# Windowed attention with the softmax divisor applied to outputs instead of probabilities, and turnings two tiles behind the scores

## The chip, the cores and the metric

One core of a Trainium2 chip runs the whole program. The metric is the device time of one execution in microseconds (us); the kernel before was run three times, and the median stands. Apart from that, one execution was profiled, and every row below is from its trace. Engines: PE is TensorE, DVE is VectorE, ACT is ScalarE, POOL is GpSimd, SP issues DMAs. PEld is TensorE's weight load.

## What is computed

The program is two layers of a mixed network. The change lies in one part, windowed attention of the second network's first layer: 1024 tokens in 8 tiles of 128, 8 query heads of 64 over 2 key/value heads (4 query heads each), local keys from the tile itself and its two neighbours, 256 context keys, and a learned sink score per head that joins the softmax but has no value.

```python
def window_attn(q, k, v, kc, vc, sink):
    ...
    s_loc = jnp.einsum('bnqgrd,bnkgd->bngrqk', qb, kw).astype(jnp.float32) * scale
    s_loc = jnp.where(valid[None, :, None, None], s_loc, -jnp.inf)
    s_ctx = jnp.einsum('bnqgrd,bcgd->bngrqc', qb, kc).astype(jnp.float32) * scale
    ...
    p = jax.nn.softmax(jnp.concatenate([s_loc, s_ctx, s_sink], axis=-1), axis=-1).astype(v.dtype)
    out = (jnp.einsum('bngrqk,bnkgd->bnqgrd', p[..., :w3], vw)
           + jnp.einsum('bngrqc,bcgd->bnqgrd', p[..., w3:w3 + nctx], vc))
    return out.reshape(bsz, n, ATTN_HEADS * ATTN_DIM)
```

The softmax is exponentials divided by their sum. The division can be made on the probabilities (5 blocks of 128 keys for each query and head) or on the outputs (64 numbers for each query and head): the result is the same up to rounding.

## The kernel before, in words

`stage_attn` (from L4235) is one stage of the program: its engines start together behind a barrier and end in one. In it each engine has its own instruction stream, in program order, and the streams meet only in semaphores. P is 128, NT is 8 tiles, GH is 4 heads for each of the two key/value groups g, and NPH = 5 is the number of steps x of a tile. A tile of 128 queries has five blocks of 128 keys (four for the first and the last tile, which have one neighbour): up to three local ones, then two of context.

All streams but POOL's are written around the same outer loop over n, from 0 to NT + LAG - 1, with an inner loop over the five steps x:

- PE, `scores(n, x)` (L4275 to L4297): step 0 makes the scores of the second context block for all heads (L4296), steps 1 to 4 those of one head of each group (two heads) against the local keys (L4288) and the first context block (L4291). Scores alternate between two pairs of PSUM banks, and each waits until the step two before it has been evicted.
- ACT, `context(n)` (L4427) evicts the scores of step 0 into the tile's score buffer Sc. DVE, `local(n, h)` evicts those of steps 1 to 4 with scale and mask (L4358) and takes the row maxima (L4364); `maxima(n)` (L4369 to L4371) joins the sink and negates.
- ACT, `exps` (L4418) makes the exponentials of tile n - 1 in place in Sc, two heads in each of steps 1 to 4, with the row sums beside them; L4420 makes the sink's.
- DVE, `sums(n - 1)` (L4376, L4377), behind `maxima(n)`: adds the sink's exponential and takes the reciprocal.
- POOL (L4396) multiplies the exponentials of a tile by the reciprocals, head by head, in place. This is the only work of POOL in the stage.
- PE, `turn(z)` (L4310): the probabilities of one key block of tile n - LAG are transposed for all eight heads, eight 128x128 turnings into a ring of three banks (ps4 to ps6, `tbank`), four to a bank. z counts the (tile, key block) pairs. The first one of a tile waits for POOL's semaphore s_p. ACT, `copies(z)` (L4406) evicts the two banks to PT.
- PE, `values(z - 1)` (L4320), behind `turn(z)`: values times the turned probabilities of the block before, summed over the blocks of a tile in bank ps7, with the 64 output columns of each group on its own half of the partitions. ACT, `outputs` (L4410), copies the finished tile into MB (its tensor is hA in the rows) in step 1 of the pass after, behind that step's copies, and the next tile's first `values` waits for it.

LAG is 3: while the scores of tile n are made, the exponentials of n - 1 are made, tile n - 2 is with POOL, and tile n - 3 is turned and multiplied by the values. There are four score buffers (NB), and a buffer is used again when all turnings of tile n - 4 are done.

ACT's order in one pass is thus: context(n); exponentials 0, 1 of tile n - 1 and copies of a block and, in step 1, the outputs; then exponentials and copies in steps 2, 3 and 4. The stage after it is the mLSTM's, which begins behind the barrier.

Of the kernel before, what the change touches and what calls it, by code (L numbers as in the profile page):

```python
# [10 lines left out]
ALU = mybir.AluOpType  # L11
ACT = mybir.ActivationFunctionType
AX = mybir.AxisListType

P = 128
SEQ = 1024
D = 1024
NT = SEQ // P
# [4216 lines left out]
def stage_attn(nc, C, A, S, MB):  # L4235
# [3 lines left out]
    GH = 4  # L4239
    NPH = GH + 1  # L4240
    NB = 4
    LAG = 3
    D_ = AT_D
    with Stage(nc, "attn") as st:
        madd = st.sb("madd", [P, LOC + P])
# [1 line left out]
        Sc = [st.sb(f"Sc{i}", [P, 2, GH, KW]) for i in range(NB)]  # L4247
        PT = [st.sb(f"PT{i}", [P, 2, GH * P]) for i in range(4)]
        mx, nmx, ls, es, rd = ([st.sb(f"{x}{i}", [P, 2 * GH]) for i in range(NB)] for x in ("mx", "nmx", "ls", "es", "rd"))
        s_sk, s_sc, s_el, s_ec, s_m, s_mh, s_rd, s_e, s_v, s_p, s_tr, s_cp, s_pv, s_po = (  # L4250
            st.sem(x) for x in ("sink", "scores", "evloc", "evctx", "max", "headmax", "recip", "exp", "dve", "p", "turned", "copied", "pv", "out"))
        block = st.block()
        scale = D_ ** -0.5

# [8 lines left out]
        zs = [(n, x) for n in range(NT) for x in range(len(keys(n)))]  # L4263
        z_of = {nx: z for z, nx in enumerate(zs)}
        z_end = [z_of[(n, len(keys(n)) - 1)] + 1 for n in range(NT)]
        tbank = lambda z, g: C.ps[4 + (2 * z + g) % 3]

        @block.sync
        def _(eng):
# [2 lines left out]
        @block.tensor  # L4272
        def _(eng):
            def scores(n, x):
                y = NPH * n + x  # L4275
                if y >= 2:
                    n2, x2 = divmod(y - 2, NPH)
                    if x2 == 0:
                        eng.wait_ge(s_ec, n2 + 1)
                    else:  # L4280
                        eng.wait_ge(s_el, GH * n2 + x2)
                bank = [C.ps[2 * (y % 2) + g] for g in range(2)]
                qs = slice(n * P, (n + 1) * P)
                at, lo, nb = *blocks(n)[0], len(blocks(n))
                row = [slice(D_ * g, D_ * (g + 1)) for g in range(2)]
                if x:
                    for g in range(2):
                        eng.matmul(bank[g][:, at * P:(at + nb) * P], S.bq[row[g], x - 1, qs], S.bk[row[g], lo * P:(lo + nb) * P],  # L4288
                                   start=True, stop=True, tile_position=(D_ * g, 0))
                    for g in range(2):  # L4290
                        ins = eng.matmul(bank[g][:, LOC:], S.bq[row[g], x - 1, qs], S.kc[row[g], 0:P],  # L4291
                                         start=True, stop=True, tile_position=(D_ * g, 0))
                else:
                    for h in range(GH):
                        for g in range(2):
                            ins = eng.matmul(bank[g][:, h * P:(h + 1) * P], S.bq[row[g], h, qs], S.kc[row[g], P:],  # L4296
                                             start=True, stop=True, tile_position=(D_ * g, 0))  # L4297
                ins.then_inc(s_sc, 1)

            def turn(z):  # L4300
                n, x = zs[z]
                kb = keys(n)[x][0]
                if x == 0:
                    eng.wait_ge(s_p, n + 1)
                for g in range(2):
                    w = 2 * z + g
                    if w >= 3:
                        eng.wait_ge(s_cp, w - 2)
                    for h in range(GH):
                        ins = eng.transpose(tbank(z, g)[:, h * P:(h + 1) * P], Sc[n % NB][:, g, h, kb * P:(kb + 1) * P], C.ident[:, :])  # L4310
                    ins.then_inc(s_tr, 1)

            def values(z):
                n, x = zs[z]
                eng.wait_ge(s_cp, 2 * z + 2)
                if x == 0 and n:
                    eng.wait_ge(s_po, n)
                for g in range(2):
                    cs = slice(D_ * g, D_ * (g + 1))
                    ins = eng.matmul(C.ps[7][cs, :], S.bv[:, keys(n)[x][1], cs], PT[z % 4][:, g, :],  # L4320
                                     start=(x == 0), stop=(z + 1 == z_end[n]), tile_position=(0, D_ * g))
                ins.then_inc(s_pv, 1)

            for n in range(NT + LAG):
                for x in range(NPH):
                    if n < NT:
                        scores(n, x)
                    z = z_of.get((n - LAG, x))
                    if z is not None:
                        turn(z)  # L4330
                        if z:
                            values(z - 1)
            values(len(zs) - 1)

        @block.vector
        def _(eng):
            step = Steps(eng, s_v)

            step(eng.memset(madd[:, :], 0.0))
            step(eng.tensor_scalar(madd[:, 0:P], C.up_incl[:, :], 1.0, 1e30, ALU.subtract, ALU.mult))  # L4340
            step(eng.tensor_scalar(madd[:, 2 * P:LOC], C.low_incl[:, :], 1.0, 1e30, ALU.subtract, ALU.mult))
            eng.wait_ge(s_sk, 16)

            def local(n, h):
                q = n % NB
                at, nb = blocks(n)[0][0], len(blocks(n))
                lo = at * P
                ranges = [(lo, LOC + P)] if at + nb == 3 else [(lo, (at + nb) * P), (LOC, LOC + P)]
                if h == 0:
                    if n >= NB:  # L4350
                        eng.wait_ge(s_tr, 2 * z_end[n - NB])
                        eng.wait_ge(s_p, n - NB + 1)
                    if at + nb < 3:
                        eng.memset(Sc[q][:, :, :, (at + nb) * P:LOC], -1e30)
                eng.wait_ge(s_sc, NPH * n + h + 2)
                for g in range(2):
                    for c, e in ranges:
                        ins = eng.scalar_tensor_tensor(Sc[q][:, g, h, c:e], C.ps[2 * ((NPH * n + h + 1) % 2) + g][:, c:e], scale,  # L4358
                                                       madd[:, c:e], ALU.mult, ALU.add)
                ins.then_inc(s_el, 1)  # L4360
                if h == 0:
                    eng.wait_ge(s_ec, n + 1)
                eng.wait_ge(s_el, GH * n + h + 1)
                eng.tensor_reduce(mx[q][:, :].rearrange("p (g h) -> p g h", g=2)[:, :, h], Sc[q][:, :, h, lo:], AX.X, ALU.max).then_inc(s_mh, 1)  # L4364

            def maxima(n):
                q = n % NB
                eng.wait_ge(s_mh, GH * (n + 1))
                step(eng.tensor_tensor(mx[q][:, :], mx[q][:, :], sink[:, :], ALU.max))  # L4369
                step(eng.tensor_tensor(es[q][:, :], sink[:, :], mx[q][:, :], ALU.subtract))  # L4370
                eng.tensor_scalar(nmx[q][:, :], mx[q][:, :], -1.0, None, ALU.mult).then_inc(s_m, 1)  # L4371

            def sums(n):
                q = n % NB
                eng.wait_ge(s_e, n + 1)
                step(eng.tensor_tensor(ls[q][:, :], ls[q][:, :], es[q][:, :], ALU.add))  # L4376
                eng.reciprocal(rd[q][:, :], ls[q][:, :]).then_inc(s_rd, 1)  # L4377

            for n in range(NT + 1):
                for h in range(GH):  # L4380
                    if n < NT:
                        local(n, h)
                if n < NT:
                    maxima(n)
                if n:
                    sums(n - 1)

        @block.gpsimd
        def _(eng):
            for n in range(NT):  # L4390
                q, lo = n % NB, blocks(n)[0][0] * P
                eng.wait_ge(s_rd, n + 1)
                for g in range(2):
                    for h in range(GH):
                        i = GH * g + h
                        ins = eng.tensor_scalar(Sc[q][:, g, h, lo:], Sc[q][:, g, h, lo:], rd[q][:, i:i + 1], None, ALU.mult)  # L4396
                ins.then_inc(s_p, 1)

        @block.scalar
        def _(eng):  # L4400
            def copies(z):
                for g in range(2):
                    eng.wait_ge(s_tr, 2 * z + g + 1)
                    if g == 0 and z >= 4:
                        eng.wait_ge(s_pv, z - 3)
                    eng.activation(PT[z % 4][:, g, :], tbank(z, g)[:, :], ACT.Copy).then_inc(s_cp, 1)  # L4406

            def outputs(n):
                eng.wait_ge(s_pv, z_end[n])
# [11 lines left out]

            def context(n):
                if n >= NB:
                    eng.wait_ge(s_tr, 2 * z_end[n - NB])
                eng.wait_ge(s_sc, NPH * n + 1)
                for g in range(2):
                    ins = eng.activation(Sc[n % NB][:, g, :, LOC + P:], C.ps[2 * ((NPH * n) % 2) + g][:, :]  # L4427
# [3 lines left out]
            for n in range(NT + LAG):  # L4431
                for x in range(NPH):
# [5 lines left out]
                    if z is not None:  # L4438
                        copies(z)
                        if x == 1 and n > LAG:  # L4440
                            outputs(n - LAG - 1)
            outputs(NT - 1)


# [138 lines left out]
```

## Time and profile before

| | |
|---|---|
| median of 3 runs | 4540.08 us (4534.22 to 4540.29) |
| profiled execution, its own time | 4536.73 us |
| its span, first to last instruction | 4535.0 us |
| mean granted TensorE clock | 0.948 of full |
| stage_attn in the trace | about 1887 to 2049 us from the span's start |
| busy in the span: PE, DVE, ACT, POOL | 4070.3, 2801.5, 1056.3, 660.4 us |

Times in the rows are microseconds from the first instruction of the span, "mean ns" is the mean duration of one instruction, and the number behind "idle before" or in square brackets is how long the engine stood idle just ahead of the instruction, with what released it. The own time of the profiled execution is 1.7 us over its span.

### The profile page before, as it was taken

The numbers are of one execution on the slowest core, as the hardware profiler recorded it, in microseconds if no ns is written. First come the engines' busy times: TensorE is split into PE (matmuls) and PEld (weight loads), VectorE is DVE, ScalarE is ACT, GpSimd is POOL, SyncE is SP. The second block draws the span as 40 slices with busy tenths as digits, with TensorE's granted clock in tenths as the row PEclk, the third lists the DMA queues.
The fourth block names the chain that finished last, engine by engine and source line by source line (L and its number), as shares of the span: only waits on it lengthen the run. The fifth ranks groups of instructions, "written<-read, shape, count | busy, mean of one in ns | idle before, by whom it ended". The sixth has DMA issues, their size and how long they took to land. (4 is left out here: it accounts for less than half of the span.)

```text
span 4535.0 us, 42063 instructions
## 1 busy us (share of the span) xinstructions
PE 4070.3 (90%) x14786; PEld 1972.1 (43%) x14786; DVE 2801.5 (62%) x4383; ACT 1056.3 (23%) x2005; POOL 660.4 (15%) x497
## 2 busy tenths in 40 slices
PE   8999998997889899886849999988999994999996
PEld 3444444693444454446423333334354541333332
DVE  3555554544667417655767777755646476778775
ACT  3334452244010311273121111112210112111111
POOL 1010110200000002293102222210000000222220
PEclk9999999998999999898969999999999996999998
DMA  5122225547537221107239999962012105999995
GB/s 116 45 65 70 65 68 162 159 125 251 149 102 241 71 51 58 42 1 217 58 137 333 346 337 329 331 226 72 12 51 72 51 36 200 331 330 331 338 345 201
DMA packets 495132, 739.91 MB, mean 163 GB/s; under 512 B 131094, under 2 KB 237430, under 8 KB 494968
## 3 DMA queue, kind: packets, MB, share of 16 engines
q1 hardware_dynamic: 471752, 694.28, 44.4%
q0 software_dynamic: 10016, 36.18, 3.0%
q10 hardware_dynamic: 13200, 7.34, 0.6%
q8 instruction: 93, 1.52, 0.1%
q14 instruction: 71, 0.58, 0.0%
HBM read 660.65 MB, written 77.06 MB: 163 GB/s over the span
## 5 line engine op out<-in xcount | busy, mean ns | idle before, releaser
L507 PE MATMUL ps<-hT,pr_w 128*128 128x512 f32 x1344 | 590.7, 597 | 5.1 <-issue 3.8
L507 PEld LDWEIGHTS ps<-hT,pr_w 128*128 128x128 f32 x1344 | 255.2, 192 | 321.3 <-issue 318.4
L2742 PE MATMUL ps<-X,moe_hT 128*128 128x512 f32 x512 | 224.1, 596 | 0.0
L2742 PE MATMUL ps<-moe_wd,moe_hT 128*128 128x512 f32 x512 | 222.4, 592 | 0.0
L2847 DVE TENSOR_TENSOR ffn_w12g<-ffn_w12g,ffn_w11g 128x1024 f32<-128x1024 f32 x64 | 78.2, 1222 | 158.4 <-DMA ffn_w11u<-in_moe_w_up 158.4
L2742 PEld LDWEIGHTS ps<-X,moe_hT 128*128 128x128 f32 x512 | 96.6, 191 | 115.9 <-issue 115.9
L2742 PEld LDWEIGHTS ps<-moe_wd,moe_hT 128*128 128x128 f32 x512 | 96.0, 190 | 114.8 <-issue 114.8
L2354 DVE TENSOR_TENSOR X<-X,ps 128x512 f32<-128x512 f32 x192 | 118.2, 681 | 35.4 <-PE ps L2303 34.2
L2723 PE MATMUL ps<-ffn_w22g,moe_xg 128*64 128x512 f32 x256 | 122.2, 612 | 18.8 <-POOL moe_xg L2686 17.5
L2681 POOL TENSOR_TENSOR moe_xg<-moe_xT 128x256 f32<-128x256 f32 x16 | 77.4, 4839 | 387.0 <-ACT moe_xT L2803 387.0
L2077 PE MATMUL ps<-ple_w,mix 128*128 128x512 f32 x256 | 121.1, 629 | 6.0 <-DMA ple_w<-in_ple_w_gate 6.0
L4396 POOL TENSOR_SCALAR attn_Sc<-attn_Sc,attn_rd 128x640 f32<-128x640 f32 (+1 forms) x64 | 116.7, 1848 | 56.0 <-DVE attn_rd L4377 56.0
L2478 POOL MEMSET route_wr<- 128x256 f32 x2 | 0.6, 311 | 849.3 <-POOLq L78 849.3
L2723 PE MATMUL ps<-ffn_w22u,moe_xg 128*64 128x512 f32 x256 | 122.6, 614 | 0.0
L887 DVE TENSOR_SCALAR pr_cv<-pr_raw,pr_gw 128x1024 f32<-128x1024 f32 x24 | 20.0, 833 | 163.3 <-ACT pr_raw L673 163.1
L2723 PE MATMUL ps<-ffn_w21u,moe_xT 128*64 128x512 f32 x256 | 115.1, 592 | 0.0
L2723 PE MATMUL ps<-ffn_w11u,moe_xg 128*64 128x512 f32 x256 | 115.1, 592 | 0.0
L2723 PE MATMUL ps<-ffn_w12u,moe_xg 128*64 128x512 f32 x256 | 115.1, 592 | 0.0
L2723 PE MATMUL ps<-ffn_w12g,moe_xg 128*64 128x512 f32 x256 | 115.1, 592 | 0.0
L2723 PE MATMUL ps<-ffn_w11g,moe_xg 128*64 128x512 f32 x256 | 115.1, 592 | 0.0
L2723 PE MATMUL ps<-ffn_w21g,moe_xT 128*64 128x512 f32 x256 | 115.1, 592 | 0.0
L473 POOL TENSOR_TENSOR pr_QQ<-pr_lr,pr_cA 128x512 f32<-128x512 f32 x8 | 11.3, 1413 | 584.6 <-PE ps L603 517.1
(805 smaller groups left out, 8903.4 us busy)
## 6 DMA issues: line engine op xcount, KB each, us to landing
moe_wd<-in_moe_w_down SPq DMA_DIRECT2D x32, 2048.0 KB, 16.8
X<-in_moe_w_down SPq DMA_DIRECT2D x32, 2048.0 KB, 18.4
ffn_w12g<-in_moe_w_gate SPq DMA_DIRECT2D x32, 1024.0 KB, 8.5
ffn_w12u<-in_moe_w_up SPq DMA_DIRECT2D x32, 1024.0 KB, 11.9
ffn_w21g<-in_moe_w_gate SPq DMA_DIRECT2D x32, 1024.0 KB, 12.7
ffn_w21u<-in_moe_w_up SPq DMA_DIRECT2D x32, 1024.0 KB, 14.1
ffn_w11g<-in_moe_w_gate SPq DMA_DIRECT2D x60, 512.0 KB, 10.8
ffn_w11u<-in_moe_w_up SPq DMA_DIRECT2D x60, 512.0 KB, 12.2
```

The lines of the kernel that those rows point to most:

```text
L473: tts = lambda o_, a, b, op: step(eng.tensor_tensor(o_, a, b, op))
L507: ins = eng.matmul(C.ps[r % NRING][:, :], w[:, (n // 2) % NW, k, (n % 2) * P:(n % 2 + 1) * P], HT[:, k, half * BANK:(half + 1) * BANK], st ...
L887: step(eng.tensor_scalar(out, r[:, 0:SEQ], wt[:, 0:1], None, ALU.mult))
L2077: ins = eng.matmul(C.ps[(u % nq) * ns + i][:, :], LT[:, k, t * P:(t + 1) * P], ws[i][:, c % ws[i].shape[1], k, :], start=(k == 0), stop=(k ...
L2354: eng.tensor_tensor(h, h, bank(p, t), ALU.add if sg > 0 else ALU.subtract).then_inc(s_acc, 1)
L2478: eng.memset(wr[:, :, :], 0.0).then_inc(s_z, 1)
L2681: eng.tensor_tensor(xs[:, 0, :, :], x21, x22, ALU.add).then_inc(s_S, 1)
L2723: ins = eng.matmul(C.ps[bank][TH * m:TH * (m + 1), :], left(x, q, k), rows(b, m, q, k), start=(k == 0), stop=(k == QK - 1), tile_position= ...
L2742: ins = eng.matmul(C.ps[6 + half][:, :], hT[:, QK * h + k, :], down(q, h)[:, k, half * BANK:(half + 1) * BANK], start=(h == 1 and k == 0), ...
L2847: eng.tensor_tensor(piece(out, m, q, c), piece(a, m, q, c), piece(b, m, q, c), ALU.subtract).then_inc(s_T, 1)
L4396: ins = eng.tensor_scalar(Sc[q][:, g, h, lo:], Sc[q][:, g, h, lo:], rd[q][:, i:i + 1], None, ALU.mult)
```

## The change

The division moves from the probabilities to the outputs, and LAG becomes 2.

- POOL's scaling of Sc is gone. The turnings now take the bare exponentials and wait for them alone (s_e, from ACT).
- POOL's `widened(n)` spreads the 8 reciprocals of each token over 512 columns (4 head pairs x 2 groups x 64) in one of two buffers `wide`.
- PE's `shares(n)`, behind the last turnings of a tile, multiplies the four 128x128 pieces of `wide` by the identity, which turns them so that tokens lie along the columns as they do in the outputs. It takes a place in the ring of three banks, so ring positions are counted anew (`ring_at`, `share_at`).
- ACT's `shares(n)`, behind the copies of the tile's last block (and behind the exponentials of that step), evicts this to the one buffer `share`. It waits until the product that used that buffer for tile n - 1 is made (s_n).
- POOL's `normed(n)` multiplies the outputs in MB by `share` in place; POOL's order is widened(0), widened(1), then widened(n) and normed(n - 2) in turn, and the last two normed.
- DVE's `sums` waits for the `wide` of four tiles before; waits for buffers of Sc go by the shares' count.

```diff
@@ -4239,7 +4239,7 @@
     GH = 4
     NPH = GH + 1
     NB = 4
-    LAG = 3
+    LAG = 2
     D_ = AT_D
     with Stage(nc, "attn") as st:
         madd = st.sb("madd", [P, LOC + P])
@@ -4247,8 +4247,10 @@
         Sc = [st.sb(f"Sc{i}", [P, 2, GH, KW]) for i in range(NB)]
         PT = [st.sb(f"PT{i}", [P, 2, GH * P]) for i in range(4)]
         mx, nmx, ls, es, rd = ([st.sb(f"{x}{i}", [P, 2 * GH]) for i in range(NB)] for x in ("mx", "nmx", "ls", "es", "rd"))
-        s_sk, s_sc, s_el, s_ec, s_m, s_mh, s_rd, s_e, s_v, s_p, s_tr, s_cp, s_pv, s_po = (
-            st.sem(x) for x in ("sink", "scores", "evloc", "evctx", "max", "headmax", "recip", "exp", "dve", "p", "turned", "copied", "pv", "out"))
+        wide, share = [st.sb(f"wide{i}", [P, GH, 2, AT_D]) for i in range(2)], st.sb("share", [P, GH, P])
+        s_sk, s_sc, s_el, s_ec, s_m, s_mh, s_rd, s_e, s_v, s_wd, s_tr, s_cp, s_pv, s_po, s_n = (
+            st.sem(x) for x in ("sink", "scores", "evloc", "evctx", "max", "headmax", "recip", "exp", "dve", "wide", "turned", "copied", "pv", "out",
+                                "normed"))
         block = st.block()
         scale = D_ ** -0.5
 
@@ -4263,7 +4265,9 @@
         zs = [(n, x) for n in range(NT) for x in range(len(keys(n)))]
         z_of = {nx: z for z, nx in enumerate(zs)}
         z_end = [z_of[(n, len(keys(n)) - 1)] + 1 for n in range(NT)]
-        tbank = lambda z, g: C.ps[4 + (2 * z + g) % 3]
+        ring_at = lambda z, g: 2 * z + g + zs[z][0]
+        share_at = lambda n: 2 * z_end[n] + n
+        rbank = lambda w: C.ps[4 + w % 3]
 
         @block.sync
         def _(eng):
@@ -4301,18 +4305,27 @@
                 n, x = zs[z]
                 kb = keys(n)[x][0]
                 if x == 0:
-                    eng.wait_ge(s_p, n + 1)
+                    eng.wait_ge(s_e, n + 1)
                 for g in range(2):
-                    w = 2 * z + g
+                    w = ring_at(z, g)
                     if w >= 3:
                         eng.wait_ge(s_cp, w - 2)
                     for h in range(GH):
-                        ins = eng.transpose(tbank(z, g)[:, h * P:(h + 1) * P], Sc[n % NB][:, g, h, kb * P:(kb + 1) * P], C.ident[:, :])
+                        ins = eng.transpose(rbank(w)[:, h * P:(h + 1) * P], Sc[n % NB][:, g, h, kb * P:(kb + 1) * P], C.ident[:, :])
                     ins.then_inc(s_tr, 1)
+
+            def shares(n):
+                w = share_at(n)
+                eng.wait_ge(s_wd, n + 1)
+                eng.wait_ge(s_cp, w - 2)
+                for h in range(GH):
+                    ins = eng.matmul(rbank(w)[:, h * P:(h + 1) * P], wide[n % 2][:, h].rearrange("p g d -> p (g d)"), C.ident[:, :],
+                                     start=True, stop=True)
+                ins.then_inc(s_tr, 1)
 
             def values(z):
                 n, x = zs[z]
-                eng.wait_ge(s_cp, 2 * z + 2)
+                eng.wait_ge(s_cp, ring_at(z, 1) + 1)
                 if x == 0 and n:
                     eng.wait_ge(s_po, n)
                 for g in range(2):
@@ -4328,6 +4341,8 @@
                     z = z_of.get((n - LAG, x))
                     if z is not None:
                         turn(z)
+                        if z + 1 == z_end[n - LAG]:
+                            shares(n - LAG)
                         if z:
                             values(z - 1)
             values(len(zs) - 1)
@@ -4348,8 +4363,7 @@
                 ranges = [(lo, LOC + P)] if at + nb == 3 else [(lo, (at + nb) * P), (LOC, LOC + P)]
                 if h == 0:
                     if n >= NB:
-                        eng.wait_ge(s_tr, 2 * z_end[n - NB])
-                        eng.wait_ge(s_p, n - NB + 1)
+                        eng.wait_ge(s_tr, share_at(n - NB))
                     if at + nb < 3:
                         eng.memset(Sc[q][:, :, :, (at + nb) * P:LOC], -1e30)
                 eng.wait_ge(s_sc, NPH * n + h + 2)
@@ -4373,6 +4387,8 @@
             def sums(n):
                 q = n % NB
                 eng.wait_ge(s_e, n + 1)
+                if n >= NB:
+                    eng.wait_ge(s_wd, n - NB + 1)
                 step(eng.tensor_tensor(ls[q][:, :], ls[q][:, :], es[q][:, :], ALU.add))
                 eng.reciprocal(rd[q][:, :], ls[q][:, :]).then_inc(s_rd, 1)
 
@@ -4387,23 +4403,42 @@
 
         @block.gpsimd
         def _(eng):
+            def widened(n):
+                eng.wait_ge(s_rd, n + 1)
+                if n >= 2:
+                    eng.wait_ge(s_tr, share_at(n - 2) + 1)
+                eng.tensor_copy(wide[n % 2][:, :, :, :], rd[n % NB][:, :].rearrange("p (g h) -> p h g", g=2).unsqueeze(3)
+                                .to_broadcast([P, GH, 2, D_])).then_inc(s_wd, 1)
+
+            def normed(n):
+                eng.wait_ge(s_po, n + 1)
+                eng.wait_ge(s_cp, share_at(n) + 1)
+                out = MB[:, 4:8, n * P:(n + 1) * P]
+                eng.tensor_tensor(out, out, share[:, :, :], ALU.mult).then_inc(s_n, 1)
+
             for n in range(NT):
-                q, lo = n % NB, blocks(n)[0][0] * P
-                eng.wait_ge(s_rd, n + 1)
-                for g in range(2):
-                    for h in range(GH):
-                        i = GH * g + h
-                        ins = eng.tensor_scalar(Sc[q][:, g, h, lo:], Sc[q][:, g, h, lo:], rd[q][:, i:i + 1], None, ALU.mult)
-                ins.then_inc(s_p, 1)
+                widened(n)
+                if n >= LAG:
+                    normed(n - LAG)
+            for n in range(NT - LAG, NT):
+                normed(n)
 
         @block.scalar
         def _(eng):
             def copies(z):
                 for g in range(2):
-                    eng.wait_ge(s_tr, 2 * z + g + 1)
+                    w = ring_at(z, g)
+                    eng.wait_ge(s_tr, w + 1)
                     if g == 0 and z >= 4:
                         eng.wait_ge(s_pv, z - 3)
-                    eng.activation(PT[z % 4][:, g, :], tbank(z, g)[:, :], ACT.Copy).then_inc(s_cp, 1)
+                    eng.activation(PT[z % 4][:, g, :], rbank(w)[:, :], ACT.Copy).then_inc(s_cp, 1)
+
+            def shares(n):
+                w = share_at(n)
+                eng.wait_ge(s_tr, w + 1)
+                if n:
+                    eng.wait_ge(s_n, n)
+                eng.activation(share[:, :, :].rearrange("p h t -> p (h t)"), rbank(w)[:, :], ACT.Copy).then_inc(s_cp, 1)
 
             def outputs(n):
                 eng.wait_ge(s_pv, z_end[n])
@@ -4421,7 +4456,7 @@
 
             def context(n):
                 if n >= NB:
-                    eng.wait_ge(s_tr, 2 * z_end[n - NB])
+                    eng.wait_ge(s_tr, share_at(n - NB))
                 eng.wait_ge(s_sc, NPH * n + 1)
                 for g in range(2):
                     ins = eng.activation(Sc[n % NB][:, g, :, LOC + P:], C.ps[2 * ((NPH * n) % 2) + g][:, :]
@@ -4439,6 +4474,8 @@
                         copies(z)
                         if x == 1 and n > LAG:
                             outputs(n - LAG - 1)
+                        if z + 1 == z_end[n - LAG]:
+                            shares(n - LAG)
             outputs(NT - 1)
 
 
```

## Rows read from the trace of the kernel before

**Rows 1.** The page: busy time, share of the span and instructions of each engine.
```profile
span 4535.0 us, 42063 instructions
PE 4070.3 (90%) x14786; PEld 1972.1 (43%) x14786; DVE 2801.5 (62%) x4383; ACT 1056.3 (23%) x2005; POOL 660.4 (15%) x497
```

**Rows 2.** Groups of instructions by line and form, 1887 to 2050 us, line 4396.
```profile
L4396 POOL TENSOR_SCALAR attn_Sc<-attn_Sc,attn_rd 128x640 f32<-128x640 f32 x56 | 104.4, 1889 | 8.9 <-DVE attn_rd L4377 8.9
...
L4396 POOL TENSOR_SCALAR attn_Sc<-attn_Sc,attn_rd 128x512 f32<-128x512 f32 x8 | 12.4, 1561 | 47.1 <-DVE attn_rd L4377 47.1
```

**Rows 3.** Busy time by stretch, one pass of n in each; first, columns.
```profile
core 0: us, PE busy (x) PEld busy (x) DVE busy (x) ACT busy (x) POOL busy (x), PEclk, DMA share, GB/s
...
1907.10:1918.90 11.80, 7.81 (x48) 4.93 (x48) 11.46 (x17) 7.79 (x19) 6.57 (x5) 0.75 0.00 1
1918.90:1938.50 19.60, 15.83 (x94) 10.44 (x96) 14.20 (x18) 11.74 (x25) 19.22 (x12) 0.72 0.00 1
1938.50:1955.90 17.40, 15.58 (x114) 8.94 (x110) 13.81 (x20) 14.09 (x33) 14.88 (x9) 1.00 0.00 1
...
1973.30:1990.20 16.90, 15.58 (x110) 9.02 (x108) 11.88 (x18) 13.38 (x30) 14.92 (x8) 1.00 0.00 1
...
2007.10:2023.10 16.00, 10.28 (x60) 5.28 (x60) 1.23 (x8) 12.13 (x28) 14.90 (x9) 0.97 0.00 1
2023.10:2038.00 14.90, 12.95 (x60) 6.82 (x60) 0.00 (x0) 6.13 (x11) 14.89 (x9) 0.80 0.00 0
```

**Rows 4.** Timeline of pass 4 and into pass 5: start, duration, instruction, idle before.
```profile
1939.65 1.09 ACT L4427 ACTIVATE attn_Sc<-ps 128x512 f32<-128x512 f32 x2 [0.69 <-PE ps L4296]
...
1942.15 0.83 ACT L4418 ACTIVATE attn_Sc<-attn_Sc,attn_nmx 128x640 f32<-128x640 f32 x1 [0.33 <-DVE attn_nmx L4371]
...
1944.80 0.60 ACT L4410 ACTIVATE hA<-ps 128x512 f32<-128x512 f32 x1
...
1945.55 1.08 PE L4320 MATMUL ps<-attn_PT,bv 128*64 128x512 f32 x4 [1.32 <-ACT hA L4410]
...
1952.76 0.92 PE L4288 MATMUL ps<-bk,bq 64*128 64x384 f32 x4
...
1953.83 1.09 PE L4310 MATMUL ps<-ident,attn_Sc 128*128 128x128 f32 x8
...
1955.86 1.16 PE L4296 MATMUL ps<-kc,bq 64*128 64x128 f32 x16
...
1957.51 0.20 DVE L4377 RECIPROCAL attn_rd<-attn_ls 128x8 f32<-128x8 f32 x1
```

**Rows 5.** Timeline: PE's waits for POOL and its pace after them.
```profile
1924.75 1.97 PE L4310 MATMUL ps<-ident,attn_Sc 128*128 128x128 f32 x8 [3.73 <-POOL attn_Sc L4396]
...
1930.30 1.08 PE L4320 MATMUL ps<-attn_PT,bv 128*64 128x512 f32 x4
...
2023.16 1.97 PE L4310 MATMUL ps<-ident,attn_Sc 128*128 128x128 f32 x8 [3.90 <-POOL attn_Sc L4396]
```

**Rows 6.** Timeline of the next stage, four 128x128 products in eight records.
```profile
2125.38 1.06 PE L4087 MATMUL ps<-ml_q,ml_k 128*128 128x128 f32 x8
```

**Rows 7.** Groups by line and form, POOL, whole span: other work on 512 columns.
```profile
L3944 POOL TENSOR_TENSOR abp_trig<-abp_w 128x512 f32<-128x512 f32 x5 | 11.4, 2278 | 1.8 <-DVEq L3816 1.3
...
L4051 POOL TENSOR_TENSOR hx<-hx 128x512 f32<-128x512 f32 x6 | 7.7, 1298 | 0.5 <-DVE hx L4189 0.5
L4056 POOL TENSOR_TENSOR hx<-hx,ml_rn 128x512 f32<-128x512 f32 x6 | 7.2, 1213 | 10.7 <-DVE ml_rn L4156 10.7
...
L1197 POOL MEMSET gdn_T<- 128x512 f32 x4 | 2.2, 540 | 0.0
```

**Rows 8.** Timeline: last scores, last copies of pass 8, the last tile.
```profile
2003.54 0.70 PE L4288 MATMUL ps<-bk,bq 64*128 64x256 f32 x4
...
2019.06 1.09 ACT L4406 ACTIVATE attn_PT<-ps 128x512 f32<-128x512 f32 x2
...
2042.49 1.08 PE L4320 MATMUL ps<-attn_PT,bv 128*64 128x512 f32 x4 [1.32 <-ACT hA L4410]
...
2048.54 0.60 ACT L4410 ACTIVATE hA<-ps 128x512 f32<-128x512 f32 x1 [1.23 <-PE ps L4320]
```

## The prediction

> **What bounds the kernel now.** The page comes first: the span is 4535.0 us, PE is busy for 90% of it and POOL for 15% [rows 1]. The edit touches one stage alone, and the groups by line say where it lies and what it is worth: the scaling of the probabilities (L4396) is 104.4 us of POOL work in 56 instructions of 1889 ns and 12.4 us in the eight short ones [rows 2]. The stretches of the stage show who is the bound when [rows 3]. I call a pass of the outer loop over n "pass n". Pass 3 (1918.9 to 1938.5) has POOL busy for 19.2 of 19.6 us: PE waits for it. Passes 4 and 6 last 17.4 and 16.9 us with PE busy for 15.6, so there PE is the bound. Of the last three passes, without scores, the first two are 16.0 and 14.9 us, with POOL again busy for 14.9; the last ends at 2049.1 [rows 3, 8].
>
> The order of time says what a pass consists of [rows 4]. A step with scores, turnings and values follows the last at 3.10 us (scores of x=4 at 1952.76, context scores of the next pass at 1955.86), with PE never idle: scores 1.06, turnings and values 2.04, half of it each. The one gap is in step x=1: values waited 1.32 us until ACT had written the outputs. ACT's chain up to there is context at 1939.65, copies, two exponentials from 1942.15 (0.33 us waited), copies, outputs at 1944.80 for 0.60, values at 1945.55: 5.9 us, or 5.6 without the wait. Values hold PE for 1.0 more, and then come the scores of x=2. Last, DVE's reciprocal of a pass comes 4.95 us after its last scores began (its end at 1957.71 against 1952.76); a signal from one engine to the next takes 0.1, my estimate from these rows.
>
> **The change part by part.**
>
> (a) The probabilities' scaling goes, 116.8 us of POOL. On the path it is PE's waits for POOL: 3.73 us in pass 3 and 3.90 at the tail's second pass [rows 5], and little in the other passes, where PE is the bound.
>
> (b) LAG 2 in place of 3 takes one of the three passes without scores from the end, and gives pass 2, so far only scores (11.8 us [rows 3]), turnings of tile 0. From the first turnings in pass 3 (1924.75) to its end (1938.5) is 13.7 us; with context scores before them 1.2 and the new shares 1.0, pass 2 becomes 16, from 1907.1 to 1923.1.
>
> (c) PE gets four 128x128 products against the identity per tile. Eight such records took 1.06 us in the next stage [rows 6]: 1.0 a tile. Pass 3 is then 16.9 (pass 6, which waited for no POOL) + 1.0 = 18.0 and ends at 1941.1; its x=4 scores begin 4.1 earlier (1.06 + 2.04 + 1.0), at 1937.
>
> (d) ACT gets one 128x512 eviction per tile, 0.60 like the outputs. By itself it would be hidden: ACT is busy for 13.4 to 14.1 of a pass's 17 [rows 3].
>
> (e) The wait that comes with it is what I think decides. ACT's shares(n) in pass n+2 waits for normed(n-1). POOL does widened(n+1) before normed(n-1), and widened(n+1) needs the reciprocal of tile n+1, which DVE makes after the maxima of tile n+2, at the end of that same pass. ACT is in order: behind its wait stand the next pass's context eviction, copies and exponentials. Let S be the start of the x=4 scores. The reciprocal is there at S+4.95; signals of 0.1, widened and normed (2.86, see f) bring S+8.15; the eviction S+8.75; then ACT's chain of 5.6, values at S+14.35, scores of x=2 at S+15.35, two steps of 3.10: the next S is S+21.6. A pass goes from 16.9 or 17.4 to 21.6. PE's shares are hidden in it: PE stands still meanwhile, in all over 4 us. The other new waits cost nothing: PE's shares(n) needs widened(n), made at the end of pass n+1, a whole pass before; DVE's sums need the `wide` of four tiles before, and the score buffers are free two passes before they are wanted. The covers are POOL's idleness and the fourth buffer.
>
> (f) POOL's two prices. Widened is one 128x512 copy from a broadcast: nearest is the scaling of 512 columns, one input, 1561 ns [rows 2]. Below it bounds the 512-column fill, 540; above it the dearest 128x512 product, 2278. Normed has two inputs and works in place: 1298 ns in the nearest row; the ends are 1213 and 2278 [rows 7]. I take 1.56 and 1.3; ends 1.75 and 4.6 against 2.86 together, times six waits (shares 1 to 6): 7 us less, 10 more.
>
> The Trainium skill (GPSIMD Engine Reference, 3.1) prices a one-input loop of 512 elements at about 0.77 us, half of the 1561 ns row. By it each wait would be 0.8 us shorter, and the whole 5 us less. A one-input row of this stage stands against it, so the sum goes by the row.
>
> (g) TensorE's clock. After the 3.73 and 3.90 us of idleness, PE worked at the lower of its levels (0.5 of full): from 1924.75 to 1930.30 it did turnings, scores and turnings in 5.55 us that take 3.1 at full speed, 1.2 against 2.4 GHz [rows 4, 5], so 2.4 lost; the stretch 2023.1 to 2038.0 has 0.80 granted, while passes 4 and 6, with gaps of 1.3, have 1.00 [rows 3]. In the new pass PE does one scores step and one tile of turnings in pieces between S+7.3 and S+14.35, the last idle piece 3.3 us long. That is nearer to the idle rows than to the 1.3, so I take a fall each time: 2.4 us lost in passes 4 to 7, 1 in pass 8 (there ACT is the slower anyway), 2.4 in pass 9. The ends are 0 and 3 us each.
>
> (h) The tail. Pass 8 has turnings and exponentials of tile 7. From S of pass 7: eviction at S+8.3, values S+12.9, then three ACT-bound steps of 2.7 to 2.9; the last exponential ends at S+20.2 (before, its step's copies began at 2019.06, with the last scores at 2003.54: S+15.5 [rows 8]). Reciprocal, widened(7), normed(5) hold shares(6) until S+24.0 and its copy until S+24.6; copies and outputs, values of tile 7 at S+27.5. From there before took 6.65 us (2042.49 to the end of outputs at 2048.54 + 0.60 [rows 8]); shares add 1.0 on PE, and normed(7) stands last with 1.3 and its signal. End: S+36.9.
>
> **The sum.** S of pass 3 is 1937; four passes of 21.6 give 2023.4; the end is at 2060.3 where before had 2049.1: +11. With the clock (4 x 2.4 + 1 + 2.4 = 13) it is +24. Before ran 4536.7 in the profiled execution (span 4535.0), 3.4 below the median of 4540.1 of the runs shown: 4561 by its own time, 4564 by the median. I say 4562.
>
> **Rivals.**
> 1. The wait is there, but the clock stays at full. For it: PE does some work in the gap, where the two rows had none. Against: that is 2.1 us of work in 7. It gives +11: 4549. With the lower POOL prices (-7) it would be +4, no measurable change.
> 2. Faster: the wait on normed is met before ACT gets there, so only (a), (b), (c) count. Pass 2 16, passes 3 to 7 18.0 each, pass 8 12.1 + 1.0 (2007.1 to the last copies, 2019.1 [rows 8]), pass 9 11.1 + 1.0 + 1.5 for normed: 132.7 against the 142.0 from 1907.1 to 2049.1, so -9: 4530. It decides if normed(n-1) ends before ACT has copied the last turnings, about S+4.4. The reciprocal alone is at S+4.95 in the trace, so only a misread order (or DVE far ahead of PE) could bring it.
> 3. More is lost: the low clock outlasts two steps, or lasts the pass. PE's 16 us of a pass would cost 8 more at half speed in part of the passes: 4580 and over. Against: in pass 3 full speed came back 5.6 us after the work did.
> 4. The shorter lag ends nothing sooner, for PE is the bound in the middle passes and its work is the same. That is in the sum for 4 us (pass 2 grows from 11.8 to 16) and has no chance of its own.
>
> **How the numbers follow.** The forecast (wait and clock both) 0.60, rival 1 0.23, rival 2 0.06, rival 3 0.05, and 0.06 for a wait half hidden, around +5. Range: 4547 (rival 1 with a little off) to 4575 (dearest POOL prices with the clock). A measurement here tells about 0.2%, 9 us, from no change. Slower takes the forecast, rival 3 and most of rival 1: 0.83; no change the half-hidden case and rival 1 with cheap POOL: 0.11; faster 0.06.
>
> **What would show it.** Right: ACT idle for 4 us ahead of the context eviction or the shares' copy in passes 4 to 8, put down to POOL normed; passes of 22 to 24 us; PE waiting about 3 us ahead of the first values of a tile; a granted clock of 0.8 to 0.9 where it was 1.00; POOL busy for about 23 us in place of 117. Wrong: passes of 18 us and shares' copies that wait for nothing (rival 2); passes near 21.6 with clock 1.00 (rival 1); or widened and normed far from 1.6 and 1.3.

## The result and the profile after

The changed kernel takes 4546.49 us (median of 19 runs, 4538.33 to 4555.56), the kernel before 4536.27 in the 19 runs made beside it. The ratio is 1.0023, 95% interval 1.0016 to 1.0029: 10 us slower, where 22 were forecast.

Its profiled execution has a span of 4551.9 us, 17 over that of before, but spans vary outside of the stage too (4380.0 us of this one lie outside, 4372.8 of before, 4371.8 of a second trace of the changed kernel; 4368.0 to 4381.7 in the twelve traces of this document), so the comparisons below are made inside it: from the start of the first context scores to the end of the last write of the attention outputs. That is 1886.95 to 2049.14 in before, 162.2 us, and 1884.96 to 2056.83 after, 171.9 us: 9.7 more, which agrees with the 10 us of the medians.

The page of the changed kernel, engines' busy time:

```profile
span 4551.9 us, 42183 instructions
PE 4085.5 (90%) x14850; PEld 1985.2 (44%) x14850; DVE 2802.0 (62%) x4383; ACT 1059.1 (23%) x2013; POOL 561.8 (12%) x449
```

POOL lost 98.6 us of work against [rows 1], and the program is slower. The changed kernel's passes of n, busy time by stretch with the columns of [rows 3], from pass 2 to pass 9:

```profile
1904.70:1919.80 15.10, 15.07 (x100) 10.23 (x102) 13.28 (x18) 12.07 (x26) 0.61 (x1) 0.87 0.00 1
1919.80:1938.00 18.20, 16.39 (x120) 9.88 (x116) 14.64 (x20) 13.90 (x33) 0.61 (x1) 1.00 0.00 1
1938.00:1959.30 21.30, 18.12 (x118) 10.38 (x116) 11.90 (x18) 13.80 (x31) 1.84 (x2) 0.92 0.00 1
1959.30:1981.80 22.50, 19.33 (x118) 11.25 (x116) 11.88 (x18) 13.92 (x31) 1.84 (x2) 0.85 0.00 1
1981.80:2003.30 21.50, 18.32 (x118) 10.44 (x116) 11.87 (x18) 13.81 (x31) 1.84 (x2) 0.92 0.00 1
2003.30:2024.10 20.80, 17.40 (x113) 11.05 (x112) 11.21 (x27) 13.83 (x31) 1.84 (x2) 0.84 0.00 1
2024.10:2043.80 19.70, 15.38 (x78) 7.72 (x77) 2.26 (x8) 12.92 (x30) 3.09 (x4) 0.83 0.00 0
2043.80:2056.90 13.10, 9.73 (x60) 5.18 (x58) 0.00 (x0) 6.52 (x12) 3.11 (x3) 1.00 0.00 1
```

Pass 3 is 18.2 us; passes 4 to 7 are 20.8 to 22.5 where passes 4 and 6 of before had 17.4 and 16.9. The granted clock (last column but two) is 0.84 to 0.92 there, where [rows 3] have 1.00. What the engines waited for in the stage (total, times, longest):

```profile
ACT attn_share L4441 <- POOL hA L4417: 21.6, 6, 4.1
PE ps L4333 <- ACT hA L4445: 18.1, 7, 3.0
```

Six waits of the shares' copy for normed, 21.6 us, and PE's wait for the outputs ahead of a tile's first values, which was 1.32 us in [rows 4], is now up to 3.0. One of them in order of time, with the scores of x=4 that began at 1999.35:

```profile
1999.35 0.92 PE L4292 MATMUL ps<-bk,bq 64*128 64x384 f32 x4
...
2004.06 0.20 DVE L4393 RECIPROCAL attn_rd<-attn_ls 128x8 f32<-128x8 f32 x1
2004.33 0.61 POOL L4410 COPY attn_wide<-attn_rd 128x512 f32<-128x512 f32 x1 [19.69 <-DVE attn_rd L4393]
...
2004.90 1.27 POOL L4417 TENSOR_TENSOR hA<-hA,attn_share 128x512 f32<-128x512 f32 x1
...
2006.27 0.60 ACT L4441 ACTIVATE attn_share<-ps 128x512 f32<-128x512 f32 x1 [4.07 <-POOL hA L4417]
...
2006.76 1.08 ACT L4462 ACTIVATE attn_Sc<-ps 128x512 f32<-128x512 f32 x2
...
2011.24 0.64 ACT L4445 ACTIVATE hA<-ps 128x512 f32<-128x512 f32 x1
...
2012.03 1.98 PE L4333 MATMUL ps<-attn_PT,bv 128*64 128x512 f32 x4 [2.98 <-ACT hA L4445]
```

This is the chain: reciprocal (L4393), widened (L4410), normed (L4417), the shares' copy (L4441), then the context eviction of the next pass (L4462), the outputs (L4445), and at its end PE's values (L4333), which take 1.98 us at the lower clock where they take 1.08 at the upper.

### The profile page after: what moved, and what is told of

Its sections match the earlier page's. It is cut to its first block and busy times, and to the rows that moved or that the text cites. A ratio compares the mean times of both kernels' runs of the same rounds, so it can differ in the third digit from the quotient of the medians.

```text
span 4551.9 us, 42183 instructions
## 1 busy us (share of the span) xinstructions
PE 4085.5 (90%) x14850; PEld 1985.2 (44%) x14850; DVE 2802.0 (62%) x4383; ACT 1059.1 (23%) x2013; POOL 561.8 (12%) x449
## 5 line engine op out<-in xcount | busy, mean ns | idle before, releaser
L2354 DVE TENSOR_TENSOR X<-X,ps 128x512 f32<-128x512 f32 x192 | 118.2, 681 | 35.4 <-PE ps L2303 34.2
L2723 PE MATMUL ps<-ffn_w21u,moe_xT 128*64 128x512 f32 x256 | 115.1, 592 | 0.0
L2723 PE MATMUL ps<-ffn_w12g,moe_xg 128*64 128x512 f32 x256 | 115.1, 592 | 0.0
L2723 PE MATMUL ps<-ffn_w11g,moe_xg 128*64 128x512 f32 x256 | 115.1, 592 | 0.0
L2723 PE MATMUL ps<-ffn_w11u,moe_xg 128*64 128x512 f32 x256 | 115.1, 592 | 0.0
L2723 PE MATMUL ps<-ffn_w21g,moe_xT 128*64 128x512 f32 x256 | 115.1, 592 | 0.0
L2723 PE MATMUL ps<-ffn_w12u,moe_xg 128*64 128x512 f32 x256 | 115.1, 592 | 0.0
L673 ACT ACTIVATE pr_raw<-ps 128x512 f32<-128x512 f32 x56 | 33.4, 596 | 244.2 <-PE ps L507 244.2
L2694 POOL DMA_INDIRECT scratch_xacc<-moe_ye,idx x32 | 73.8, 2307 | 131.9 <-DVE moe_ye L2861 127.3
## 6 DMA issues: line engine op xcount, KB each, us to landing
ffn_w11g<-in_moe_w_gate SPq DMA_DIRECT2D x60, 512.0 KB, 10.7
```

The costliest lines, as they stand in the source:

```text
L673: eng.activation(raw[:, cidx[n] % 2, 3 + half * BANK:3 + (half + 1) * BANK], ps, ACT.Copy).then_inc(s_ev, 1)
L2354: eng.tensor_tensor(h, h, bank(p, t), ALU.add if sg > 0 else ALU.subtract).then_inc(s_acc, 1)
L2694: eng.indirect_dma_start(xacc, bass.IndirectOffsetOnAxis(ap=idx[:, e:e + 1], axis=0), ye[e % 2][:, :], None, compute_op=ALU.add).then_inc( ...
L2723: ins = eng.matmul(C.ps[bank][TH * m:TH * (m + 1), :], left(x, q, k), rows(b, m, q, k), start=(k == 0), stop=(k == QK - 1), tile_position= ...
```

## The experiments

Ten runs were made: nine altered kernels and the changed one a second time. Each row gives the ratio to the kernel before (95% interval), and from one trace the stage, the lengths of passes 2 to 6, and what lies behind the start of pass 3 (each pass from one start of context scores to the next). Before with LAG 2 was executed 2 times, widened twice 3 and outputs early 5; the others 8 to 11.

| kernel | ratio | stage, us | passes 2 to 6 | from pass 3 on |
|---|---|---|---|---|
| before | 1 | 162.2 | 11.8, 19.6, 17.4, 17.4, 16.9 | 130.2 |
| changed | 1.0023 (1.0016 to 1.0029) | 171.9 | 15.1, 18.2, 21.3, 22.5, 21.5 | 137.0 |
| changed, second trace | 1.0030 (1.0020 to 1.0040) | 172.2 | 14.8, 18.2, 21.4, 22.6, 21.5 | 137.2 |
| normed first | 0.9984 (0.9975 to 0.9993) | 149.1 | 13.9, 18.2, 17.8, 17.8, 17.8 | 115.1 |
| two shares | 0.9976 (0.9967 to 0.9985) | 149.0 | 13.9, 18.2, 17.8, 17.8, 17.8 | 115.1 |
| widened twice | 1.0043 (1.0028 to 1.0057) | 174.1 | 13.9, 18.2, 22.1, 23.3, 22.0 | 140.1 |
| filler | 1.0007 (0.9997 to 1.0017) | 162.7 | 13.9, 18.2, 19.9, 19.9, 19.9 | 128.7 |
| filler in the tail too | 1.0005 (0.9996 to 1.0015) | 160.3 | 13.9, 18.2, 19.9, 19.9, 19.9 | 126.3 |
| LAG 3 | 1.0034 (1.0024 to 1.0044) | 175.2 | 11.8, 14.8, 18.2, 22.7, 21.5 | 143.3 |
| LAG 3, two shares | 0.9989 (0.9980 to 0.9998) | 158.0 | 11.8, 14.7, 18.2, 17.8, 17.8 | 126.0 |
| before with LAG 2 | 1.027 (1.0251 to 1.0288) | 282.9 | 31.3, 36.3, 34.2, 34.2, 34.1 | 231.4 |
| outputs early | 0.9951 (0.9937 to 0.9964) | 142.0 | 16.2, 16.3, 16.4, 16.4, 16.4 | 105.9 |

**Is it the wait?** Two edits take it away in different ways.

```diff
             for n in range(NT):
-                widened(n)
                 if n >= LAG:
                     normed(n - LAG)
+                widened(n)
```

> POOL's order is changed to normed(n-2), widened(n), so ACT's copy of shares(n) no longer waits behind the reciprocal of tile n+1. Theory A (the wait of ACT for normed is the cost): the shares' copies wait for nothing on POOL, passes 3 to 7 last about 18 us in place of 21 to 22, the stage from the first scores to the last instruction falls from 171.9 to about 152 us, 10 under before's 162.2; time about 4526, ratio to before 0.998. Theory B (the cost is in the added work on PE and ACT itself, or in the clock, and the wait is filled by other slack): stage stays at about 172, ratio 1.002.

```diff
-        wide, share = ..., st.sb("share", [P, GH, P])
+        wide, share = ..., [st.sb(f"share{i}", [P, GH, P]) for i in range(2)]
...
-                if n:
-                    eng.wait_ge(s_n, n)
+                if n >= 2:
+                    eng.wait_ge(s_n, n - 1)
```

Normed and the shares' copy then take `share[n % 2]`.

> POOL's order as changed, but share has two buffers, so the copy waits for the normed of two tiles before. Theory A: the same as with the order mended, stage about 152 us, ratio 0.998; no copy of shares waits for POOL. Theory C (it is POOL's order in itself that delays something else, such as the outputs, and not ACT's wait): stage stays near 172, ratio 1.002.

Both give 149 us and ratios of 0.998. Busy time of pass 4 with normed first:

```profile
1933.80:1951.60 17.80, 16.48 (x118) 9.97 (x116) 11.87 (x18) 13.98 (x31) 1.88 (x2) 1.00 0.00 1
```

The shares' copy in it, by the timeline, follows PE and no longer POOL; the second line is the sum of such waits in the stage with two shares, where no wait for POOL is left:

```profile
1950.76 0.60 ACT L4441 ACTIVATE attn_share<-ps 128x512 f32<-128x512 f32 x1 [0.24 <-PE ps L4322]
...
ACT attn_share L4441 <- PE ps L4322: 1.5, 6, 0.2
```

Theory A holds: the wait is the cost. The 149 were 3 below the 152 expected, 1.2 of it pass 2 (13.9 against the changed kernel's 15.1). The stage is 13 us under before; the times of the whole program are 7 and 11 under it, with 4 us to either side. That two shares leave POOL's order as it is and gain the same rules out theory C.

**Does POOL's time stand on the path one to one?**

```diff
...
+                eng.tensor_copy(spare[:, :, :, :], rd[n % NB][:, :].rearrange("p (g h) -> p h g", g=2).unsqueeze(3)
+                                .to_broadcast([P, GH, 2, D_])).then_inc(s_x, 1)
+                eng.wait_ge(s_x, n + 1)
                 eng.tensor_copy(wide[n % 2][:, :, :, :], rd[n % NB]...
```

> POOL makes the widened copy twice (once into a spare tile), 0.61 us more and a signal of 0.1 in each tile. If POOL's two operations stand one to one on the path in six passes, the stage grows by 6 x 0.7 = 4 us, to about 176, and ACT's waits for POOL from 21.6 to about 26. If the wait is only partly on the path, the growth is under 2.

ACT's wait for POOL in its waits:

```profile
ACT attn_share L4445 <- POOL hA L4421: 25.7, 6, 4.7
```

The waits grew by 4.1 us as expected; passes 4 to 6 by 0.9, 0.8 and 0.5, and all from pass 3 on by 3.1. So 3.1 of the 4.1 us stand on the path, most of it and not all. Passes 4 to 6 and 9 grew by 0.5 to 0.9 each, passes 7 and 8 by 0.3 together, with granted clocks within 0.01 of the changed kernel's; why those two took up the rest was not tried.

**What do the falls of the clock cost?** PE's gap is filled with products nobody reads.

Each pass gets ten of them, 2.40 us of PE by the timeline.

```diff
+            def filler(n):
+                eng.wait_ge(s_ec, n + 1)
+                for i in range(10):
+                    eng.matmul(C.ps[2 * ((NPH * n) % 2) + i % 2][:, 0:P], C.ident[:, :], C.ident[:, :], start=True, stop=True)
...
+                        if x == 1 and LAG + 2 <= n < NT:
+                            filler(n)
                         if z:
                             values(z - 1)
```

> PE makes 10 unused products of the identity by itself (2.7 us at full clock) in step 1 of passes 4 to 7, in the gap ahead of the first values of a tile, once the context scores have been evicted; their bank is overwritten by the next scores. If the clock falls in that gap are what passes 4 to 7 cost beyond 20.7 us each (0.6, 1.9, 0.9 us and the like), the granted clock stays at 1.00 in them, each lasts 20.6 to 20.8, and the stage is 3 to 5 us shorter than 171.9. If the clock costs nothing here, the passes stay as they are or grow by what the products overrun.

Busy time of passes 5 and 8:

```profile
1959.30:1979.20 19.90, 18.96 (x138) 12.22 (x136) 11.91 (x18) 13.82 (x31) 1.84 (x2) 1.00 0.01 1
...
2018.00:2037.00 19.00, 14.68 (x76) 7.53 (x73) 1.39 (x8) 12.84 (x29) 3.19 (x4) 0.82 0.00 0
```

ACT's wait for POOL, and the idle time that is left ahead of the first values of pass 4:

```profile
ACT attn_share L4448 <- POOL hA L4424: 21.6, 6, 4.1
...
1948.15 1.08 PE L4333 MATMUL ps<-attn_PT,bv 128*64 128x512 f32 x4 [0.76 <-ACT hA L4452]
```

The waits for POOL are the same 21.6 us, the clock is 1.00 in passes 4 to 7, and passes 4 to 6 take 19.9: 8.3 us less from pass 3 on. More than the 3 to 5 expected, for I had put a pass at full clock at 20.7. Pass 8 still fell (0.82), so it got the products too (the wait there is on the last evictions of scores):

```diff
-                        if x == 1 and LAG + 2 <= n < NT:
+                        if x == 1 and LAG + 2 <= n <= NT:
```

> The same unused products as in the kernel with filler, now in step 1 of pass 8 too (passes 4 to 8). There pass 8 still showed a granted clock of 0.82. If all that was left of the falls' cost is there, pass 8 goes to 1.00 and the part of the stage behind the start of pass 3 falls from 128.7 to 126 to 128 us (ACT is the slower engine in pass 8, so most of the fall is hidden); the falls then cost 137.0 - 127 = 10 us in all in the changed kernel's trace. If PE's pace matters in pass 8 as it does in the others, it falls by over 2.5 us, to under 126.

Busy time of pass 8, which was 19.0 us at 0.82 in the trace above (this trace's stage starts 4.5 us earlier):

```profile
2013.50:2029.80 16.30, 14.22 (x95) 8.85 (x92) 1.41 (x8) 12.62 (x29) 2.59 (x4) 1.00 0.00 1
```

126.3 us from pass 3 on: 2.4 less by pass 8 (2.7 in the pass, 0.3 given back behind it), and 137.0 - 126.3 = 10.7 for the falls together. ACT being the slower engine hid less of it than the prediction's 1 us had it. This also splits the cost of the wait: from pass 3 on the changed kernel takes 137.0 us and the one with normed first 115.1, with the clock at 1.00. Of the 21.9 between them, 11.2 (126.3 - 115.1) are the wait at full clock and 10.7 the falls that come with it. The unaltered changed kernel, once more:

> The changed kernel unaltered, for a second trace: how much the falls of the clock differ between two executions. If they hit each pass by chance, passes 4 to 6 (21.3, 22.5, 21.5 us) come out in another pattern between 19.9 and 22.5, and pass 2 anywhere between 13.9 and 16; if the waits fix them, the pattern stays. POOL and ACT rows stay the same in either case: six waits of about 4 us but the last.

The pattern stays (21.4, 22.6, 21.5 against 21.3, 22.5, 21.5): in both traces the falls come with the waits, not by chance. Pass 2 is another matter: it has no such wait, and took between 13.9 and 16.2 us in the traces with the divisor on the outputs and LAG 2, by its granted clock; why that fell in some of them stays open. In the trace of outputs early (below) it took 16.2 with the clock at 0.80:

```profile
1905.90:1922.00 16.10, 16.10 (x100) 10.81 (x102) 13.22 (x18) 12.27 (x26) 0.61 (x1) 0.80 0.00 1
```

With normed first it took 13.9 at 1.00:

```profile
1901.80:1915.70 13.90, 13.37 (x102) 8.73 (x104) 12.90 (x18) 11.16 (x26) 0.61 (x1) 1.00 0.00 1
```

**What is the shorter lag worth?** `LAG = 3` in the changed kernel, then with two shares, and `LAG = 2` in the kernel before.

> The changed kernel with LAG back at 3, so only the move of the division is left. The wait of ACT's shares copy for normed stays wherever DVE still makes maxima, which is for shares 1 to 4 in place of 1 to 6, but the stage has a third pass without scores again. Theory A: passes that begin with such a wait last 20 to 22 us, the stage is 168 to 172 us, ratio 1.001 to 1.002, so the shorter lag is worth almost nothing while the wait is there. Rival: if the lag of 2 is what brings the wait (too little distance between reciprocal and shares), LAG 3 has no waits for POOL and the stage is near 155 us, ratio 0.998.

ACT's wait for POOL:

```profile
ACT attn_share L4441 <- POOL hA L4417: 16.1, 4, 4.1
```

Four waits, as expected of theory A, but 175.2 us, over the 168 to 172. So the lag of 2 does not bring the wait. Even with the wait it is worth 3.3 us of the stage (175.2 - 171.9), which the times of the program do not tell from nothing (their intervals overlap).

> LAG 3 and two share buffers: no wait for normed and the longer lag. Theory: stage about 155 us, 6 more than the 149.0 with LAG 2 and two buffers, since pass 2 is again without turnings (11.8 in place of 13.9) and a pass without scores of 10 to 12 us is added, while one pass of 17.8 is turned into one of 13.9. Ratio 0.998 to 0.999. Rival: the lag gives nothing, stage 149 again.

158.0 against 149.0: the lag is worth 9.0 us of the stage once nothing waits, not 6. Of these, 0.8 is pass 3, which took 14.7 at a granted clock of 0.90 where pass 2 with two shares took 13.9 at 1.00. The ratios differ by 6 us, with intervals that just overlap.

> The kernel before with LAG 2 alone, POOL still scaling the probabilities. POOL gets a tile's reciprocals about 1.8 us into the pass and works on it for 14.9, and in the same pass PE wants to turn that tile: PE waits some 16 us in each pass, passes last about 32 us, the stage about 240 to 265 us, ratio 1.018 to 1.023. If POOL's work could overlap otherwise (the first heads early), passes would be near 18 and the stage shorter than 162.

The timeline of pass 3, PE's wait for POOL:

```profile
1942.23 14.89 POOL L4396 TENSOR_SCALAR attn_Sc<-attn_Sc,attn_rd 128x640 f32<-128x640 f32 x8 [17.81 <-DVE attn_rd L4377]
1957.18 1.57 PEld L4310 LDWEIGHTS ps<-ident,attn_Sc 128*128 128x128 f32 x8 [18.11 <-POOL attn_Sc L4396]
1957.18 1.97 PE L4310 MATMUL ps<-ident,attn_Sc 128*128 128x128 f32 x8 [17.92 <-POOL attn_Sc L4396]
```

Passes of 34 us and a stage of 282.9, above the 32 and the 240 to 265 expected. I had left out the falls of the clock; 0.75 to 0.80 was granted in passes 3 to 6. How much of the excess the falls are was not tried. The lag of 2 pays only when POOL's scaling is gone: the two parts of the change belong together.

**A version that beats both.** Two shares, and the outputs ahead of the step's exponentials.

```diff
+                    if x == 1 and n > LAG:
+                        outputs(n - LAG - 1)
                     if x and 1 <= n <= NT:
                         exps(n - 1, (2 * x - 2, 2 * x - 1))
...
                         copies(z)
-                        if x == 1 and n > LAG:
-                            outputs(n - LAG - 1)
```

> Two share buffers, LAG 2, and ACT's outputs in step 1 put ahead of that step's exponentials and copies, so that the first values of a tile no longer wait 1.3 us for them. Theory: passes 3 to 7 fall from 17.8 to about 16.5, PE's own work, the stage from 149.0 to about 141 us, ratio 0.995 to 0.996. Rival: ACT, busy for 14 of 17.8 us, hands its 0.6 us on to the copies and the passes gain nothing.

Busy time of pass 4:

```profile
1938.40:1954.80 16.40, 16.40 (x120) 9.92 (x118) 11.88 (x17) 13.89 (x31) 1.86 (x2) 1.00 0.01 1
```

PE is busy for all of the 16.4 us of a pass; 0.9951, or 22 us under before. Two shares alone gave 11 (0.9976). The rival, that ACT hands its 0.6 us on to the copies, is out.

## Why the prediction was wrong

The sign and the mechanism were right: step (e), ACT's wait for normed behind widened and the reciprocal, is there six times in the places named, and taking it away alone makes the change a gain, as rival 2 had priced it (-9 us forecast for a kernel without the wait; -13.1 in the stage, and ratios of 0.9984 and 0.9976). The size was not: the stage was to grow by 24 us, and grew by 9.7; 4562 was forecast as 22 over the median then known, and 10 came. The measured 4546.5 lies half a microsecond under the range. What failed is the price of the wait in steps (f) and (e), with the tail (h) built from it: POOL's widened was put at 1.56 us and takes 0.61, and the chain around it was added up from durations and waits where its links overlap; step (b) was priced at the lower clock. Together they make the sum at full clock 13 us too long. Rival 1's +11 is near the measured +10, but by luck: its condition did not hold, for the clock did fall. Term by term, against the traces at full clock:

- **(f), widened.** Priced at 1.56 us by the scaling of 512 columns, it takes 0.61; six waits make 5.7 us if all of it stands on the path (of POOL work added there, 3.1 of 4.1 us did), the largest single mistake. The row of 540 ns for a fill, which I took only as the lower end, was the nearer one. Normed, 1.27 against 1.3, was right. The rows of the changed kernel, by line and form:

```profile
L4417 POOL TENSOR_TENSOR hA<-hA,attn_share 128x512 f32<-128x512 f32 x8 | 10.1, 1267 | 9.9 <-ACT hA L4445 9.9
L4410 POOL COPY attn_wide<-attn_rd 128x512 f32<-128x512 f32 x8 | 4.9, 611 | 168.9 <-DVE attn_rd L4393 154.4 <-ACT attn_PT L4434 14.5
```

- The Trainium skill's price for 512 elements (GPSIMD Engine Reference, 3.1), 0.77 us, is given there as a best case. The measured 0.61 lies below it, so the measurement decides here; but the page was far nearer than my row.
- **(e), the chain.** A pass was to last 21.6; with widened at 0.61 that is 20.65, and the fillers show 19.9. The 0.8 is what I did not take for overlap: the shares' copy holds ACT for 0.49 (2006.27 to 2006.76), not 0.60; context to values is 5.27 (2006.76 to 2012.03), not 5.6, because an instruction of ACT that waits for nothing starts some 0.1 us before the recorded end of the one ahead, and [rows 4] lost this at each wait on top of the 0.33 I took off; and DVE, POOL and ACT hand over 0.3 us sooner in all. That is 3.1 us over passes 4 to 7, and the tail (h) has 2 more: from the scores of x=4 in pass 7 to the end it takes 32.9 us in the trace with fillers in the tail (2010.11 to 2043.04), where the forecast's 36.9, less widened's mistake in the two waits on the way (1.9), is 35.0.
- **(b), pass 2.** 16 was taken from rows at the lower clock; 13.9 at the upper, 15.1 in the changed kernel's own trace: 2 us of the sum at full clock.
- **(g), the clock.** 13 us forecast, 10.7 by the fillers from pass 3 on (137.0 - 126.3). Passes 4 to 7 lost 8.3 where 9.6 stood, pass 8 lost 2.4 where 1 stood, and pass 9 nothing where 2.4 stood. That the total came near is in part luck, for these errors cancel. In pass 9 the copy's wait was only 1.46 us, PE stood idle ahead of the first values for no longer than in before, and the granted clock stayed 1.00:

```profile
2044.47 0.60 ACT L4441 ACTIVATE attn_share<-ps 128x512 f32<-128x512 f32 x1 [1.46 <-POOL hA L4417]
...
2047.96 1.08 PE L4333 MATMUL ps<-attn_PT,bv 128*64 128x512 f32 x4 [1.32 <-ACT hA L4445]
```

- **(a), (c), (d)** were right. With the wait gone, passes are 17.8 where pass 6 of before had 16.9: 0.9 for PE's shares (1.0 forecast), nothing for ACT's copy. That PE's shares are hidden in the passes with the wait was not tried by itself; the 19.9 us are filled by the chain through POOL and ACT without them.

At full clock the sum was thus 173.4 us for the stage where the kernel with fillers has 160.3. Of these 13 us, widened has 5.7, pass 2 has 2.1, and the overlaps the rest. The falls of the clock were put 2.3 too high besides (13 against 10.7), and the changed kernel's own passes 1 and 2 gave 0.8 back (34.9 us ahead of pass 3 against 34.1 with the fillers): 186.4 forecast for the stage, 171.9 measured.

## What to carry to other kernels

When an engine's work gets cheaper, look at its order and not only at its load: POOL was idle for nine tenths of the stage, and yet the copy on ACT waited 21.6 us, because the instruction it needed stood behind one that waits for something later. A second buffer for a small tile, or two lines in another order, turned 10 us lost into 7 to 11 gained. And a wait can cost twice what it takes at full clock: in passes 4 to 6 it took 2.1 us there (19.9 against 17.8), and 1.4 to 2.6 more because TensorE came back at the lower clock.

## What the runs showed of the hardware that was not expected

- POOL's copy from a broadcast of 8 columns over 512 took 611 ns, its product with a scalar on the same 512 columns 1561 ns [rows 2].
- Unused products, 2.4 us a pass put into PE's gap, made the changed kernel's stage 9 to 12 us shorter (171.9 to 162.7 and 160.3), although ACT's waits for POOL stayed at 21.6 us: the ratio went from 1.0023 and 1.0030 to 1.0007 and 1.0005.
- One idle piece of 3.0 us ahead of a tile's first values was followed by values at the lower clock in each of passes 4 to 8, with PE at work nearly all the time until then in passes 4 to 7 (waits of 0.2 to 0.4 us in the turnings before it); I had reckoned with 5 us of idleness in pieces. With the gap filled down to 0.76 us the clock stayed at 1.00. Pieces of 1.3 to 1.9 us ahead of the first values, as with normed first, were followed by the upper clock each time (1.08 us for four values, in passes 3 to 9).
